# Two modulation steps of layer 2 moved into layer 1's routing, and two exponentials moved ahead of them

## What was changed

Steps 6 and 7 of layer 2's modulation leave the places after `("q", 0)` and `("q", 1)`, where steps 8 and 9 now stand; they take the place of the nine filling products in layer 1. Their loads move with them in the order of the ring, ahead of the first expert pair of layer 1. In both layers ScalarE's two exponentials move from the head of `gather` to `ob`, ahead of the last state product. The zeroing of the tail of `hg` moves from `places` to near the end of `offsets`, after a wait for the state products, which read the same memory.

```diff
-    late = [("mod", (l, i)) for i in (range(4, MODS) if l == 0 else range(AHEAD, 10))]
+    late = [("mod", (l, i)) for i in (range(4, MODS) if l == 0 else range(AHEAD + 2, 10))]
...
-        + ([("f", 1), ("fout", 1), ("place", 0), ahead[2], ahead[3], ("ob", 0), ("f", 3), ("fout", 3), ("busy", 9)] if l == 0
+        + ([("f", 1), ("fout", 1), ("place", 0), ahead[2], ahead[3], ("ob", 0), ("f", 3), ("fout", 3), ("mod", (1, AHEAD)), ("mod", (1, AHEAD + 1))] if l == 0
            else [("f", 3), ("fout", 3), ("place", 0), ("f", 1), ("fout", 1), ("ob", 0), ("busy", 19)])
...
-    (1, "token"): [(1, i) for i in range(AHEAD, 10)],
+    (1, "token"): [(1, i) for i in range(AHEAD + 2, 10)],
     (1, "gate"): [(1, 10), (1, 11)],
-    (0, "next"): [(1, i) for i in range(4)],
+    (0, "next"): [(1, i) for i in range(4)] + [(1, AHEAD), (1, AHEAD + 1)],
...
-                    elif kind == "gather":
+                    elif kind == "ob":
                         for n in range(2):
                             act.wait_ge(exp_in, l * 2 + n + 1)
                             if n == 0:
                                 apply(eg, g4, ACT.Exp).then_inc(exp_out, 1)
                             else:
                                 apply(col[:, 8, :], col[:, 7, :], ACT.Exp).then_inc(exp_out, 1)
+                    elif kind == "gather":
                         for t in range(SORTED):
...
                 dve.memset(hT[:, :, :], 0.0)
-                dve.memset(hg[:, :, PACK:HGW], 0.0)
...
                 dve.tensor_copy(novi[:, :], novf[:, :])
+                for h in LATE_FINAL[l]:
+                    wait_made(dve, (l, ("f", h), "f1"))
+                dve.memset(hg[:, :, PACK:HGW], 0.0)
                 dve.tensor_copy(slotcol[:, :], C("slotcol"))
```

## The program it belongs to

```python
silu_c = jax.nn.silu(c)                      # 9 rows: 1 prompt, 8 samples
for l in range(2):
    mod = silu_c @ w_mod[l] + b_mod[l]       # 1024 -> 6144, here 12 steps of 512 columns
    sh1, sc1, gt1, sh2, sc2, gt2 = jnp.split(mod, 6)
    h = rmsnorm(x, norm1_g[l]) * (1 + sc1) + sh1
    z = h @ w_in[l]                          # u, v, q, k, vr, gr, ga, gb
    ...
    x = x + gt1 * mix
    h = rmsnorm(x, norm2_g[l]) * (1 + sc2) + sh2
    # top 1 of 4 groups, then top 2 of its 8 experts, weights by softmax
    x = x + gt2 * hier_moe(h, l)             # 32 experts, 1024 -> 256 -> 1024
```

## Baseline

| what | before |
| --- | --- |
| median of 3 runs | 1609.17 us (1607.76 to 1609.87) |
| profiled execution | 1610.22 us |
| its span | 1608.6 us |
| TensorE busy | 1566.0 us (97%) |
| VectorE busy | 870.1 us (54%) |
| ScalarE busy | 274.4 us (17%) |
| chain that ended last | PE 84%, issue 6%, DMA 5%, DVE 2% |
| chain, pairs 2 to 16 of layer 1 | one piece of TensorE, 579.70 to 797.40 us |
| HBM traffic | 415.88 MB read, 43.91 MB written |

### One profiled run, no edit

The page is one execution under the profiler, slowest core; times in us unless marked ns, Lnnn a source line. Parts: engine busy times, 40 slices in busy tenths (PEclk is TensorE's granted clock), DMA queues, the critical chain, the costliest instruction groups (busy, mean ns, idle before and its releaser), DMA issues.

```text
span 1608.6 us, 24729 instructions
## 1 busy us (share of the span) xinstructions
PE 1566.0 (97%) x9910; PEld 1078.0 (67%) x9910; DVE 870.1 (54%) x1808; ACT 274.4 (17%) x566; POOL 58.4 (4%) x105
## 2 busy tenths in 40 slices
PE   6999999999999999999999999999999999999997
PEld 3899887765798544444459999877659965444443
DVE  2676764565652444334558777656476434334436
ACT  3110000112200431111131100011120033111111
POOL 0000000001001100000000000000010001000000
PEclk9999999999999999999999999999999998999999
DMA  9734675488943799999983355535896338999993
GB/s 398 309 122 158 230 285 222 168 351 335 408 150 118 305 397 421 422 420 421 424 339 139 129 190 229 210 140 228 323 418 225 145 131 327 412 421 421 421 421 140
DMA packets 49842, 461.41 MB, mean 287 GB/s; under 512 B 6000, under 2 KB 6256, under 8 KB 10176
## 3 DMA queue, kind: packets, MB, share of 16 engines
q1 hardware_dynamic: 44656, 414.38, 64.6%
q10 hardware_dynamic: 3456, 37.75, 5.6%
q0 software_dynamic: 1616, 7.69, 1.2%
HBM read 415.88 MB, written 43.91 MB: 286 GB/s over the span
## 4 chain that ended last, share of the span: by engine, by line
PE 84%; issue 6%; DMA 5%; DVE 2%; ACT 1%; POOL 1%; DVEq 0%; SPq 0%; ACTq 0%; POOLq 0%
PE ps L797 84%; DMA ring<-stream 2%; DMA state_sample_out<-ring 2%; ACT work L1252 1%; DMA ovd<-sorted_rows 0%; DVEq L1514 0%; DVE rope L1570 0%; POOL sorted_rows L763 0%; DMA cst<-consts 0%; DMA sorted_rows<-work,packed_rows 0%; DVE hT L2120 0%; DVE hT L1588 0%; ACT L1252 0%; POOL kzm L741 0%; POOL rstd L709 0%
## 5 line engine op out<-in xcount | busy, mean ns | idle before, releaser
L797 PE MATMUL ps<-ring,work 128*64 128x512 f32 x1536 | 339.7, 597 | 3.0 <-ACT work L1252 2.6
L797 PEld LDWEIGHTS ps<-ring,work 128*64 128x64 f32 x1536 | 112.4, 137 | 213.1 <-issue 211.5
L797 PE MATMUL ps<-work,ring 128*128 128x160 f32 (+2 forms) x1600 | 231.4, 308 | 0.0
L1252 ACT ACTIVATE work<-ps 128x256 f32<-128x256 f32 (+5 forms) x238 | 101.8, 442 | 737.6 <-PE ps L797 737.1
L797 PEld LDWEIGHTS ps<-work,ring 128*128 128x128 f32 x1600 | 217.5, 191 | 13.4
L797 PE MATMUL ps<-ring,hT 128*32 128x128 f32 (+2 forms) x1776 | 171.4, 313 | 4.0 <-ACT hT L1252 4.0
L797 PE MATMUL ps<-hT,ring 128*128 128x160 f32 (+2 forms) x1024 | 169.9, 321 | 2.7 <-DMA ring<-stream 2.7
L797 PEld LDWEIGHTS ps<-hT,ring 128*128 128x128 f32 x1024 | 149.3, 191 | 20.0 <-DMA ring<-stream 4.4
L797 PE MATMUL ps<-work 128*128 128x288 f32 (+3 forms) x608 | 152.2, 393 | 3.4 <-DVE hT L2094 2.6
L797 PEld LDWEIGHTS ps<-ring,hT 128*32 128x32 f32 (+1 forms) x1776 | 126.8, 132 | 41.9 <-issue 28.6
L797 PEld LDWEIGHTS ps<-work 128*128 128x128 f32 (+1 forms) x608 | 100.7, 186 | 53.9 <-issue 26.9
(11 more groups left out here) (220 smaller groups left out, 1167.6 us busy)
## 6 DMA issues: line engine op xcount, KB each, us to landing
ring<-stream SPq DMA_DIRECT2D x194, 1024.0 KB, 10.6
ring<-stream SPq DMA_DIRECT2D x95, 2048.0 KB, 8.9
state_sample_out<-ring ACTq DMA_DIRECT2D x16, 2048.0 KB, 9.1
state_out<-prm ACTq DMA_DIRECT2D x8, 512.0 KB, 4.2
work<-sorted_rows SPq DMA_DIRECT2D x6, 512.0 KB, 5.0
prm<-params SPq DMA_DIRECT2D x1, 2608.5 KB, 27.5
prm<-params POOLq DMA_DIRECT2D x1, 2608.5 KB, 15.5
cst<-consts SPq DMA_DIRECT2D x1, 1651.0 KB, 20.9
```

The lines of the kernel that those rows point to most:

```text
L797: return nc.tensor.matmul(out, lhsT, rhs, start=start, stop=stop, **k)
L1252: return act.activation(out, in_, func, **k)
```

## Timing with the edit

Run time stayed within half a per cent, up by 0.38%.

| what | before | after |
| --- | --- | --- |
| median of 5 runs | 1609.17 us (1607.76 to 1611.25) | 1615.17 us (1614.44 to 1618.63) |
| span of the profiled execution | 1608.6 us | 1613.6 us |

After to before is 1.0038, 95% interval 1.0027 to 1.0050: the changed kernel is 6.0 us slower (0.4%).

The account below looks back on a forecast made before the run. TensorE was taken to bound layer 2's columns, and a full DMA stream, with TensorE full as well, layer 1's experts. -4.7 us there and +5.5 us here gave about +1 us: 1610 us, range 1605 to 1614.

Parts of the forecast that it names:

- the forecast had +1: Whole kernel: -4.7 us from layer 2 plus 5.5 us given back in layer 1, about +1 us, 1610 us.
- Two leave: -4.7 us: Layer 2's columns: TensorE bounds, each modulation step with its fold holds it 2.34 us, so removing two gains 4.7 us.
- In layer 1 the steps cost TensorE nothing: Layer 1: the two steps stand where filling products and the wait for sorted rows were, costing TensorE nothing.
- The gather's 1.31 us wait for VectorE goes: Layer 1's gather: its 1.31 us wait for VectorE's fold goes, as the exponentials no longer hold VectorE back.
- The first pair's loads start late, run into the scatter, and the gather is late: Layer 1's routing: first two slots load from about 547 us, sorted rows queue behind; stream 5 to 6 us late.
- Some 3 to 5 us: Layer 1's gather: its predicted delay from sorted rows queued behind the first pair's late loads.
- That gives back about 5.5 us: End of layer 1's experts: the late stream and gather cost about 5.5 us.
- free DMA time: Around layer 1's scatter: 3.3 us free until 560 us by bytes, about 1.5 us ahead, against 10 us of loads.
- The lead of the stream: Layer 1's experts: a pair's loads take 14.9 us against TensorE's 14.5 us, so the lead is used up at the end.
- a lower clock: Layer 1's gather: a longer delay with a lower clock would make 1614 us; chance of slower 0.23.
- The faster case: Layer 1: several microseconds of lead left, scatter overlaps loads well, only 1 us given back, 1605.5 us; chance 0.22.

## Afterwards

### Why the prediction failed

The main cause: the two steps' slots push the loads of layer 1's first expert pair from 524 us, ahead of the routing, to 545 us, beside the scatter of the packed rows. The kernel before with only these two loads held back took 1618.72 us against 1609.79 us, 8.9 us more (interval 6.0 to 11.3). The two steps taken out of layer 2 give back 3.9 us of its trace. Together that is +5.0 us, where the forecast had +1; measured were +6.0 us, or +5.4 us against all 23 runs of the kernel before.

- "Two leave: -4.7 us", since VectorE and the queue have room in layer 2's columns: right in direction, too large. The stretch fell by 3.93 us. With one step moved it fell by 2.44 us, with the second by 1.49 us more: without a step between them TensorE waits 0.69 us at the second k column for VectorE's differences of the weights, which stand behind its rotations and its fold.
- In layer 1 the steps cost TensorE nothing: right. They stand in what was waiting, and TensorE is idle for 11.28 us behind them.
- The gather's 1.31 us wait for VectorE goes: it did, and no gain can be told. With the exponentials and the zeroing moved alone the kernel took 1611.15 us, not to be told from before; the sorted rows' transfer ended the wait instead (1.38 and 2.32 us).
- The first pair's loads start late, run into the scatter, and the gather is late: the mechanism was right, and this is the step whose size failed. "Some 3 to 5 us" measured 10.6 us, counted from the first scatter (24.45 after 13.86 us). The forecast had the sorted rows queue behind the loads, less what was free of the engines, and put no delay on the scatter itself, on whose end the sorted rows' loads wait. In fact the scatter ended about when all the load bytes had passed: 9.3, 14.5 and 20.9 us after its first issue with none, one and two 2.1 MB loads beside it. That is 5.2 and 6.5 us for each, where 2.1 MB take 5.0 us at 421 GB/s.
- "That gives back about 5.5 us", the loads' 10 us less free DMA time of about 4.8 us: this is the term that was mis-sized. Layer 1 from the first scatter to the experts' end lost 13.57 us in the traces; by the medians the late loads alone cost 8.9 us. The free time gave nothing: in the 25 us from the first scatter the engines moved 8.1 MB before and 8.2 MB after. They were full from 550 to 560 us, and then only 0.82 and 0.70 busy while scatter and sorted rows were waited for in turn. (The forecast counted the free time by bytes, 3.3 us from 550 to 560 us; by the busy share of the same rows, 0.84 and 0.81, it is 1.8 us.) The one other order that was tried didn't recover it: with the sorted rows loaded first the scatter was quick again, and layer 1 still lost 10.3 us in the trace, with 5.6 us of waits for the slots and first products at a lower clock. The median was 1614.15 us.
- The lead of the stream (how far the weight loads run ahead of TensorE), taken "to be used up at the end": borne out in part. With the sorted rows first TensorE waited 0.9 us for a slot at about 723 us, in the middle of the experts; even with the exponentials moved alone, and no byte added, it waited 0.3 us at about 720 us. In the changed kernel the lead wasn't what bound: from the second pair to the last TensorE kept its pace (220.9 after 220.6 us), and the gather's delay went through whole.
- The clock: TensorE, idle from 557.5 to 568.8 us, was granted 0.50 from 565 to 570 us, the lower of its two levels (1.2 of 2.4 GHz), and 0.51 from 575 to 580 us. Behind the wait its first expert products took 8.26 instead of 7.09 us, 16 products of the gather 3.01 instead of 1.67 us and four folds 1.11 instead of 0.66 us, 3.0 us together. From the gather's start to the second pair the changed kernel lost 2.7 us. The forecast had a lower clock only in its upper bound.

So of the 13.57 us, 10.6 are the late gather, 2.7 lie between it and the second pair, and 0.3 in all the other pairs. The faster case (a lead left, the overlap good, 1605.5 us) did not come: there was no good overlap.

One page bears on the scatter. The Trainium skill, "DMA: Bandwidth & Descriptors", section "Queues, rings and completion order", says that each DMA engine takes turns between the queues that have work, a packet at a time. The trace of the changed kernel agrees: from 552 to 556 us either queue moved 150 packets, the loads 1.10 MB in them and the scatter 0.55 MB; from 560 to 562 us the loads, the scatter and a store of states moved 50 each. From 548 to 552 us, while GpSimd was still issuing the scatter, it was 170 against 81. So in these stretches the loads, with about twice the bytes in a packet, got twice the scatter's bytes or more.

Between 543 and 568 us the same trace has, for the loads' queue and the scatter's (queue: packets, MB, share):

```profile
q1 hardware_dynamic: 740, 4.81, 50.2%
q0 software_dynamic: 672, 2.36, 24.7%
```

So a packet of the loads' queue is 6.5 KB in the mean, one of the scatter's 3.5 KB. By turns of one packet the scatter would have 35% of 421 GB/s, an estimate by that page, which takes the profile's packets for the page's: 2.36 MB in 16 us. The trace has 20.9 us from first issue to the end of its wait; without loads beside it that was 9.3 us, where the bytes alone take 5.6 us at 421 GB/s.

### What to carry to other kernels

Work that fills an idle engine is not free if its operands come through a ring: ask which later load its slot delays, and into what that load now runs. A small transfer on which everything waits should not have bulk loads beside it; here each 2.1 MB beside the scatter held it back by as long as the bulk load itself takes, or more. And where a stream is full to the end of a stage, a load moved out of free DMA time can cost its whole transfer time: here the two orders tried lost 13.6 and 10.3 us in the traces for 10.0 us of loads.

### What the runs showed of the hardware

A scatter of 2.36 MB in six indirect transfers, last issued 6.3 us after its first, ended 9.3 us after it when the engines moved nothing else (2.36 MB in all from 545 to 555 us), and 20.2 to 20.9 us after it with 4.2 MB of loads beside it. That is 10.9 to 11.6 us later, where the loads take 10.0 us at 421 GB/s. In stretches with work for both the two queues moved packets one for one (150 and 150 from 552 to 556 us of the changed kernel, 139 and 139 from 559 to 563 us with the loads held back alone), and a packet of the loads carried twice as many bytes; in others the scatter moved fewer.

TensorE's granted clock fell in this stretch in every kernel, to 0.50 to 0.69 in the lowest 5 us, and the first pair's products took 8.26 and 8.48 us where the gather had waited 11.3 and 9.9 us, and 9.75 us where they had themselves waited 4.7 us for their slot. With one step moved and a wait of 4.1 us they took 7.09 us, but with the exponentials alone, and waits of at most 2.3 us, 7.94 us; so the length of a single wait doesn't settle it.
